# A fused two-layer decoder step: causal attention in two rounds of four heads, the second with its scores as three products of halves

## The chip, the cores and the metric

The kernel runs as one program on the eight NeuronCores of one Trainium2 chip. A small input tells each core its role. Core 0 computes the whole prompt of 1024 tokens through the first layer and the last 128 tokens of its output; cores 2, 7 and 4 do the same for the first 896, 768 and 512 tokens and write the rest of the output; cores 1, 5 and 6 take the sample group; core 3 has no work. The cores don't wait for each other. The time is device microseconds of the slowest core, which is core 0.

Each core has five engines with a queue each: TensorE (PE, with its weight loads shown as PEld), VectorE (DVE), ScalarE (ACT), GpSimd (POOL) and SyncE (SP, which here only issues DMAs). They meet through semaphores alone.

## The reference

Layer 0 projects the tokens to a gated linear attention (GLA) and to a latent attention (MLA) side by side, and adds both to the residual through one output projection. Layer 1 is a gated recurrence. What the change touches is the causal softmax attention of the MLA on the prompt: 1024 queries, 8 heads, 96 values of a query or key and 64 of a value vector for each head.

```python
def blk(args):                       # one block of 128 queries
    qi, bi = args
    s = jnp.einsum('bqhd,bkhd->bhqk', qi, k, preferred_element_type=F32)
    qpos = bi * qb_size + jnp.arange(qb_size)
    s = jnp.where(kpos[None, :] <= qpos[:, None], s, -jnp.inf)
    p = jax.nn.softmax(s, axis=-1)
    return jnp.einsum('bhqk,bkhd->bqhd', p.astype(v.dtype), v)
...
o_b = attend(q, k, v).reshape(B, T, MLA_VW) * jax.nn.silu(g_b)
```

All of it is float32. `k` and `q` come out of projections and a norm per head.

## The kernel before

Core 0 goes through blocks of code one after another, with all engines meeting between two: `norm_project_even` (input projection and GLA), `mla_heads` (queries, keys and values of the heads), `prompt_attention`, `finish_even` (output projection of layer 0), and `recur_and_out` (layer 1). The change is in `prompt_attention`; all its core 0 instructions carry names that begin with `l_`.

**Products.** A product of two float32 tiles is one matmul in the program; the trace shows it as two records with a weight load each. In most other stages the kernel avoids that: each factor is split into a high part of the type float32r (ACT copies it, `split_high`, line 192) and a low part, the rest (DVE subtracts, `split_low`, line 197), and the product is taken as three float32r matmuls, high with high, high with low and low with high, each of which is one record. The scores of the attention (line 989), its transposes (line 1299), its values (line 1316) and its denominators (line 1322) are float32 before the change.

**Units.** Queries come in 8 tiles of 128 tokens, numbered 0 to 7; tile i sees (i+1)*128 keys. A unit is a tile with as many heads as fill 1024 scores a query: one head in tiles 4 to 7, two in tiles 2 and 3, four in tiles 0 and 1 (the table `HEADS`). "(3, 2)" is tile 3 with the heads from 2 on. `attention_units` lists the 44 units: tile 6, then 7, 5, 4, 3, 2, 1, 0, each tile with all its eight heads. The first two units' scores and maxima are made by `mla_heads`.

**What is done for a unit n**, with the wait in front of it:

- PE, `score`: a matmul for each head and each 512 keys into one of two score buffers. It waits until ACT has used up unit n-2 (`exped`).
- DVE, `biggest_scores`: adds the causal mask to the diagonal block (line 998), takes the maximum over the keys (999) and negates it (1000), after `scored`.
- ACT: one exponential for each head (line 1363) from the scores into `pr`, which also sums the denominators, after `maxed`.
- PE, `turn`: transposes each block of 128 keys into `pt`, four blocks to each of two buffers, after `exped`.
- ACT and DVE take turns to copy the groups of up to four blocks into `prT` (lines 1372 and 1409).
- DVE: reciprocal of the denominators (1402); POOL spreads them over a diagonal matrix (line 1344).
- PE, `value`: products with V into `po`, and `c.ones` with the diagonal for the denominators, for a group of units (two units of one head, or one unit of more). There are two buffers `po`, and the group g waits until DVE has weighed group g-2.
- DVE, `weigh`: two multiplications for a group (1391, 1392) into `big`, after `valued`.

Each engine's queue goes from n to n, and the order within it is written out by hand. Here it is called slot n. On PE slot n is score(n+1), turn(n), and the values of those groups that are due. On DVE it is biggest(n+1), the reciprocal and the copies of n, and the weighing of groups whose values ended in slot n-1. On ACT it is the exponentials of n, then the copies of n. SP loads gates, the GLA output and the first output weights at the block's start and then does nothing.

Of the kernel before, what the change touches and what calls it, by code (L numbers as in the profile page):

```python
# [968 lines left out]

HEADS = (4, 4, 2, 2, 1, 1, 1, 1)  # L970


def attention_units(tiles):
# [9 lines left out]

def score_unit(pe, ps, QT, KT, i, h):

    for e in range(HEADS[i]):
        for a in range(0, (i + 1) * P, 512):
            w = min(512, (i + 1) * P - a)
            mm = pe.matmul(scores_of(ps, i)[:, e, a:a + w], QT[:, h + e, i * P:(i + 1) * P], KT[:, h + e, a:a + w],  # L989
                           start=True, stop=True)  # L990
    return mm


# [220 lines left out]

def prompt_attention(c, d, big, QT, KT, VB, gbT, s, causal, mx, out_w):

# [3 lines left out]
    units = attention_units(TILES)  # L1220
    N = len(units)
    blocks = [[(h + e, j) for e in range(HEADS[i]) for j in range(i + 1)] for i, h in units]
    parts, order = [[] for _ in units], []
# [23 lines left out]
    with ExitStack() as ctx:  # L1247
# [10 lines left out]
        turned, kept_act, kept_dve = c.sem("p_turned"), c.sem("p_kept_act"), c.sem("p_kept_dve")  # L1258
        valued, weighed = c.sem("valued"), c.sem("weighed")

        def heads(n):
# [12 lines left out]
        with nc.Block() as block:  # L1274
# [10 lines left out]
            def _(pe):  # L1285
                def score(n):
                    i, h = units[n]
                    if n >= 2:
                        pe.wait_ge(exped, n - 1)
                    score_unit(pe, s[n % 2], QT, KT, i, h).then_inc(scored, 1)  # L1290

# [63 lines left out]
            def _(act):  # L1355
                for n, (i, h) in enumerate(units):
# [2182 lines left out]
def prompt_program(nc, d, tag, seq, own, spare=()):  # L3539

    with ExitStack() as outer:
# [13 lines left out]
        with ExitStack() as layer:  # L3555
            constants_of = constants_in_sbuf(c, d, layer)
            with ExitStack() as even:
                with ExitStack() as m:
# [21 lines left out]
                    causal = c.sb(m, "causal", [P, P])  # L3580
                    mx = c.sb(m, "score_maxima", [P, TILES * HM])
                    QT = c.sb(m, "QT", [QKD, HM, SEQ])
                    KT = c.sb(m, "KT", [QKD, HM, SEQ])
# [3 lines left out]
                    with ExitStack() as place:  # L3587
                        xl_odd = c.sb(place, "x_odd_low", [P, KC, SEQ], F32R, "right")
                    big = c.sb(both, "big", [P, KC, SEQ], F32, "right")
                    first = c.sb(both, "wu0", [P, KC, P], F32, "right"), c.sb(both, "wg0", [P, KC, P], F32, "right")  # L3590

# [8 lines left out]
                    gbT = c.sb(m, "gbT", [P, HM // 2, SEQ])  # L3600
                    prompt_attention(c, d, big, QT, KT, VB, gbT, score_ps, causal, mx, out_w)

# [194 lines left out]
```

## Time and profile before

| | |
|---|---|
| three runs, median (lowest to highest) | 840.64 us (838.88 to 841.6) |
| the profiled execution, its own time | 838.04 us |
| span of core 0 in it; the next longest, core 2's | 836.1 us; 754.8 us |
| PE busy in the span | 781.7 us (93%), 4444 records |
| DVE, ACT, POOL busy | 478.1 us (57%), 419.1 us (50%), 169.3 us (20%) |
| all score records, line 989 (192) | 74.4 us |
| all transposes, line 1299 (288) | 39.9 us |
| all value records, line 1316 (576) | 41.1 us |

The profiled execution took 1.9 us more than core 0's span, and 0.3% less than the median of the three runs. A record's duration on PE has a modelled end and overlaps the next record's; what a row of PE work really takes is read from its start to the start of the next row. Bracketed text at the end of a row is the idle time of its engine just before it, and who ended it.

### The profile page before, as it was taken

To read this page: it belongs to the slowest core of one execution; us is meant where nothing else is said; L and a number is where in the kernel's file an instruction comes from. 1 tells how busy PE (TensorE), PEld (TensorE's weight loads), DVE (VectorE), ACT (ScalarE), POOL (GpSimd) and SP (SyncE) were. 2 spreads that over 40 slices of the span, in tenths; PEclk is the share of its full clock that TensorE was granted. 3 is DMA by queue.
4 is the path that set the end of the run, shared out by engine and by line. 5 is a ranking of instruction groups with operands and counts; after the bars stand their busy time and mean duration, and the time that the engine had idled before them with its cause. 6 is when DMAs were issued, how large, how long until landed. Compare 5 with 4: busy or idle time off the path is not lost. (4 is left out here: it accounts for less than half of the span.)

```text
span 836.1 us, 11552 instructions; the slowest of 8 cores (30.5 to 836.1 us)
## 1 busy us (share of the span) xinstructions
PE 781.7 (93%) x4444; PEld 620.6 (74%) x4444; DVE 478.1 (57%) x768; ACT 419.1 (50%) x661; POOL 169.3 (20%) x186
## 2 busy tenths in 40 slices
PE   5999999998999878997999998979999899999996
PEld 3878899776777777896667766758888688887872
DVE  5441212266355545997666666763324477789982
ACT  5431124576111353666544554543324459999990
POOL 2510000000122221333113122422100223252200
PEclk9999999999999997999999999989999999999999
DMA  8933223213122373000700000047222553121240
GB/s 290 319 55 64 55 72 108 76 38 110 64 67 82 101 234 76 20 13 5 248 1 2 1 1 2 2 134 219 73 79 76 154 139 98 53 72 55 75 178 29
DMA packets 69010, 74.03 MB, mean 89 GB/s; under 512 B 5442, under 2 KB 53714, under 8 KB 68946
## 3 DMA queue, kind: packets, MB, share of 16 engines
q1 hardware_dynamic: 64050, 66.32, 26.7%
q10 hardware_dynamic: 4896, 6.89, 2.3%
q8 instruction: 36, 0.59, 0.3%
q14 instruction: 28, 0.23, 0.1%
HBM read 58.23 MB, written 14.96 MB: 88 GB/s over the span
## 5 line engine op out<-in xcount | busy, mean ns | idle before, releaser
L786 PE MATMUL l_pz<-l_w_even_high,l_x_even_high 128*128 128x512 f32 (+2 forms) x256 | 95.9, 375 | 13.5 <-DVE l_w_even_low L197 12.3
L2815 PE MATMUL l_rg_u<-l_x_odd_high,l_rg_w_parts 128*128 128x512 f32 x320 | 102.4, 391 | 3.3 <-DVE l_x_odd_low L197 3.3
L786 PE MATMUL l_pz<-l_w_even_low,l_x_even_high 128*128 128x512 f32 (+2 forms) x256 | 93.2, 364 | 0.0
L786 PE MATMUL l_pz<-l_w_even_high,l_x_even_low 128*128 128x512 f32 (+2 forms) x256 | 93.2, 364 | 0.0
L989 PE MATMUL l_scores<-l_KT,l_QT 96*128 96x512 f32 (+3 forms) x192 | 74.4, 515 | 1.8 <-ACT l_KT L1141 1.8
L2815 PEld LDWEIGHTS l_rg_u<-l_x_odd_high,l_rg_w_parts 128*128 128x128 f32 x320 | 60.1, 188 | 16.8 <-DVE l_x_odd_low L197 4.0
L786 PEld LDWEIGHTS l_pz<-l_w_even_high,l_x_even_high 128*128 128x128 f32 x256 | 49.2, 192 | 23.1 <-DVE l_x_even_low L197 10.1
L2815 PE MATMUL l_rg_u<-l_x_odd_low,l_rg_w_parts 128*128 128x512 f32 x160 | 62.5, 391 | 0.0
L1344 POOL TENSOR_SCALAR l_att_diag<-l_ident,l_att_rden 128x128 f32<-128x128 f32 x64 | 37.7, 602 | 118.6 <-DVE l_att_rden L1402 116.1
L1363 ACT ACTIVATE l_pr<-l_scores,l_score_maxima 128x896 f32<-128x896 f32 (+7 forms) x64 | 47.0, 738 | 20.9 <-DVE l_score_maxima L1000 20.1
L197 DVE TENSOR_TENSOR l_w_even_low<-l_w_even,l_w_even_high 128x512 fp32r<-128x512 f32 (+2 forms) x40 | 23.5, 619 | 55.6 <-ACT l_w_even_high L192 55.5
L786 PEld LDWEIGHTS l_pz<-l_w_even_high,l_x_even_low 128*128 128x128 f32 x256 | 49.1, 192 | 6.2
L786 PEld LDWEIGHTS l_pz<-l_w_even_low,l_x_even_high 128*128 128x128 f32 x256 | 49.4, 193 | 5.6
L989 PEld LDWEIGHTS l_scores<-l_KT,l_QT 96*128 96x128 f32 x192 | 32.3, 191 | 28.1 <-issue 26.7
L1372 ACT ACTIVATE l_prT<-l_att_pt 128x512 f32<-128x512 f32 x43 | 25.7, 597 | 53.8 <-PE l_att_pt L1299 53.8
L192 ACT ACTIVATE l_w_even_high<-l_w_even 128x512 fp32r<-128x512 f32 (+2 forms) x40 | 21.7, 570 | 57.4 <-PE l_pz L766 34.9
L1299 PEld LDWEIGHTS l_att_pt<-l_ident,l_pr 128*128 128x128 f32 x288 | 33.8, 142 | 18.9 <-ACT l_pr L1363 11.4
L999 DVE TENSOR_REDUCE l_score_maxima<-l_scores 128x1 f32<-128x896 f32 (+7 forms) x44 | 45.3, 1031 | 1.5
L1299 PE MATMUL l_att_pt<-l_ident,l_pr 128*128 128x128 f32 x288 | 39.9, 277 | 5.7 <-ACT l_pr L1363 5.7
L1316 PE MATMUL l_att_po<-l_prT,l_VB 128*64 128x128 f32 x576 | 41.1, 280 | 3.1 <-DVE l_big L1392 3.1
L998 DVE TENSOR_TENSOR l_scores<-l_scores,l_causal 128x128 f32<-128x128 f32 (+2 forms) x44 | 15.8, 360 | 46.2 <-PE l_scores L989 46.0
L3436 DVE SCALAR_TENSOR_TENSOR l_rg_xc<-l_up,l_rg_vecs,l_rg_xc 128x1024 f32<-128x1024 f32 x30 | 38.7, 1288 | 6.1 <-ACT l_rg_cb L3335 5.1
(288 smaller groups left out, 1757.4 us busy)
## 6 DMA issues: line engine op xcount, KB each, us to landing
l_w_even<-in_w_in_even SPq DMA_DIRECT2D x24, 256.0 KB, 3.3
l_out_w_raw<-in_w_out_even SPq DMA_DIRECT2D x8, 512.0 KB, 4.9
l_out_res<-in_x_p SPq DMA_DIRECT2D x8, 512.0 KB, 4.3
mid_l_x_mid<-l_out_y SPq DMA_DIRECT2D x8, 512.0 KB, 2.9
l_out_w_raw<-in_w_in_odd SPq DMA_DIRECT2D x7, 512.0 KB, 6.2
l_qm<-in_x_p SPq DMA_DIRECT2D x6, 512.0 KB, 8.7
l_out_w_late<-in_w_out_odd SPq DMA_DIRECT2D x3, 1024.0 KB, 13.3
l_x_even_low_space<-mid_l_cqk SPq DMA_DIRECT2D x8, 320.0 KB, 5.0
```

What stands on the lines that cost most here:

```text
L192: return act.activation(high, whole, ACT.Copy)
L197: return dve.tensor_tensor(low, whole, high.bitcast(F32), ALU.subtract)
L786: mm = pe.matmul(z[:, 0, 0:n], x[:, k, i * P:(i + 1) * P], w[:, m % PARTS, 0:n], start=(k == 0 and part == 0), stop=(k == KC - 1 and part ...
L989: mm = pe.matmul(scores_of(ps, i)[:, e, a:a + w], QT[:, h + e, i * P:(i + 1) * P], KT[:, h + e, a:a + w], start=True, stop=True)
L999: c.dve_steps(dve, dve.tensor_reduce(mx[:, at], scores, X, ALU.max))
L1299: mm = pe.transpose(pt[at % 2][:, b - lo, :], pr[:, n % 2, b * P:(b + 1) * P], c.ident[:, :])
L1316: mm = pe.matmul(out[w, p, :], VB[:, j, head * VD:(head + 1) * VD], prT[:, n % 4, b, :], start=(j == 0), stop=(j == i), skip_group_check=True)
L1344: last = pool.tensor_scalar(diag[:, g % 2, e, :], c.ident[:, :], rden[:, m:m + 1], None, ALU.mult)
L1363: ex = act.activation(pr[:, n % 2, e * L:(e + 1) * L], heads(n)[:, e, :], ACT.Exp, bias=mx[:, m:m + 1], accum_out=den[:, m:m + 1])
L1372: act.activation(prT[:, n % 4, lo:hi, :], pt[at % 2][:, 0:hi - lo, :], ACT.Copy).then_inc(kept_act, 1)
L2815: mm = pe.matmul(out, w[:, k, :], x[:, k, ts], start=(k == 0 and part == 0), stop=(k == KC - 1 and part == 2))
L3436: last = dve.scalar_tensor_tensor(out=out_, in0=up[:, k:k + SEQ], scalar=vecs[:, n, k:k + 1], in1=out_, op0=ALU.mult, op1=ALU.add)
```

## The change

The units come in two rounds: all tiles with heads 0 to 3, then all tiles with heads 4 to 7. The number of units stays 44, 22 in each round. The scores of the second round are made from halves: `split_score_unit` (line 1007 of the new file) does the three float32r products where `score_unit` did one float32 product. The halves of heads 4 to 7 are made in the first round, in 16 pieces of 96 x 512 values (8 of the keys, 512 tokens of one head each; 8 of the queries, one tile with four heads each), at most one a slot: ACT makes the high half behind its copies, DVE the low half behind its maxima. The tables `pieces_of` and `made_by` say which piece comes in which slot, and up to which piece PE must wait. `KT_high` gets space of its own; `QT_high` takes that of the queries of heads 0 to 3 once they are used, and the low halves take the place of the wholes, so the names `l_QT_low` and `l_KT_low` in the new program stand for several of these.

Within a slot, PE now does turn(n), score(n+2), values; DVE does the reciprocal and copies of n, weighing, biggest(n+2), and then the low half.

```diff
 def attention_units(tiles):
-    order = [tiles - 2, tiles - 1] + list(reversed(range(tiles - 2)))
-    return [(i, h) for i in order for h in range(0, HM, HEADS[i])]
+    units = []
+    for of in range(0, HM, FIRST_HEADS):
+        order = list(reversed(range(tiles)))
+        if of == 0:
+            order[0:2] = reversed(order[0:2])
+        units += [(i, h) for i in order for h in range(of, of + FIRST_HEADS, HEADS[i])]
+    return units
...
+def split_score_unit(pe, ps, QT, KT, i, h):
+    (qh, ql), (kh, kl) = QT, KT
+    for e in range(HEADS[i]):
+        for a in range(0, (i + 1) * P, 512):
+            w = min(512, (i + 1) * P - a)
+            for part, (x, y) in enumerate(((qh, kh), (qh, kl), (ql, kh))):
+                mm = pe.matmul(scores_of(ps, i)[:, e, a:a + w], x[:, h + e, i * P:(i + 1) * P], y[:, h + e, a:a + w],
+                               start=(part == 0), stop=(part == 2))
+    return mm
...
+                    pe.wait_ge(qk_low, made_by[n])
+                    split_score_unit(pe, s[n % 2], (QT_high, QT_low), (KT_high, KT_low[:, FIRST_HEADS:, :]), i,
+                                     h - FIRST_HEADS).then_inc(scored, 1)
...
                 for n in range(N + 2):
-                    if 1 <= n < N - 1:
-                        score(n + 1)
                     if n < N:
                         turn(n)
+                    if n + 2 < N:
+                        score(n + 2)
                     for g, some, ends in slots[n]:
                         value(g, some, ends)
...
+                    for _, piece in pieces_of[n]:
+                        whole, high, _ = piece_at(piece)
+                        split_high(act, high, whole).then_inc(qk_high, 1)
...
                 for n in range(N + 3):
-                    if 1 <= n < N - 1:
-                        biggest(n + 1)
...
+                    if n + 2 < N:
+                        biggest(n + 2)
+                    for k, piece in pieces_of[n] if n < N else ():
+                        whole, high, low = piece_at(piece)
+                        dve.wait_ge(qk_high, k + 1)
+                        split_low(dve, low, whole, high).then_inc(qk_low, 1)
```

PE before, where tile 4 goes over into tile 3 (`l_att_pt` are transposes, `l_att_po` with `l_prT` values, with `l_att_diag` denominators; the first two rows end tile 4's last group, and `l_scores1`, `l_att_po0` and the like name one of two buffers):

```order
L1316 MATMUL l_att_po1<-l_prT,l_VB 64x128 x6
L1322 MATMUL l_att_po1<-l_att_diag,l_ones 64x128 x2
L1316 MATMUL l_att_po0<-l_prT,l_VB 64x128 x8
L1322 MATMUL l_att_po0<-l_att_diag,l_ones 64x128 x2
L989 MATMUL l_scores1<-l_KT,l_QT 128x512 x2
L1299 MATMUL l_att_pt0<-l_ident,l_pr 128x128 x4
L1299 MATMUL l_att_pt1<-l_ident,l_pr 128x128 x4
L1316 MATMUL l_att_po1<-l_prT,l_VB 64x128 x8
```

PE after, the same place in the first round:

```order
L995 MATMUL l_scores1<-l_KT,l_QT 128x384 x2
L1373 MATMUL l_att_po1<-l_prT,l_VB 64x128 x6
L1379 MATMUL l_att_po1<-l_att_diag,l_ones 64x128 x2
L1373 MATMUL l_att_po0<-l_prT,l_VB 64x128 x8
L1379 MATMUL l_att_po0<-l_att_diag,l_ones 64x128 x2
L1356 MATMUL l_att_pt0<-l_ident,l_pr 128x128 x4
L1356 MATMUL l_att_pt1<-l_ident,l_pr 128x128 x2
L995 MATMUL l_scores0<-l_KT,l_QT 128x256 x4
L1373 MATMUL l_att_po1<-l_prT,l_VB 64x128 x8
```

The scores moved from between a slot's values and the next slot's transposes to between the transposes and the values of one slot, so that they now precede tile 4's last values here, and follow the transposes ahead of the last row.

ACT before, at the last small units (a row of `l_pr` is a unit's exponentials, a row of `l_prT` a copy):

```order
L1363 ACTIVATE l_pr,l_den<-l_scores1,l_score_maxima 128x384 x2
L1372 ACTIVATE l_prT<-l_att_pt0 128x512
L1363 ACTIVATE l_pr,l_den<-l_scores0,l_score_maxima 128x256 x4
L1372 ACTIVATE l_prT<-l_att_pt0 128x512
L1363 ACTIVATE l_pr,l_den<-l_scores1,l_score_maxima 128x256 x4
```

ACT after, at the first round's last units, (1, 0) and (0, 0), and the first of the second, (7, 4):

```order
L192 ACTIVATE l_QT_low<-l_QT 96x4x128
L1420 ACTIVATE l_pr,l_den<-l_scores0,l_score_maxima 128x256 x4
L1429 ACTIVATE l_prT<-l_att_pt0 128x512
L192 ACTIVATE l_QT_low<-l_QT 96x4x128
L1420 ACTIVATE l_pr,l_den<-l_scores1,l_score_maxima 128x128 x4
L1429 ACTIVATE l_prT<-l_att_pt0 128x512
L192 ACTIVATE l_QT_low<-l_QT 96x4x128
L1420 ACTIVATE l_pr,l_den<-l_scores0,l_score_maxima 128x1024
```

A high half stands between the copy of one unit and the exponentials of the next, in 16 of the first round's 22 slots; the second round has none.

## Rows read from the trace of the kernel before

**Rows 1.** Core 0 by stretches: length, busy PE, PEld, DVE, ACT, POOL, clock, DMA.

```profile
396.55:549.36 152.81, 146.59 (x1168) 101.26 (x1169) 100.53 (x267) 75.32 (x169) 41.04 (x66) 0.99 0.11 35
514.55:517.96 3.41, 3.41 (x10) 2.08 (x10) 0.86 (x2) 0.00 (x0) 0.00 (x0) 0.50 0.00 0
```

**Rows 2.** Timeline of PE, a slot of tile 7: start, us, row.

```profile
432.93 1.99 PE L989 MATMUL l_scores<-l_KT,l_QT 96*128 96x512 f32 x4
434.75 1.04 PE L1299 MATMUL l_att_pt<-l_ident,l_pr 128*128 128x128 f32 x8
435.72 1.09 PE L1316 MATMUL l_att_po<-l_prT,l_VB 128*64 128x128 f32 x16
```

**Rows 3.** Timeline of PE, scores and transposes of tile 0, and the row after.

```profile
541.65 1.16 PE L989 MATMUL l_scores<-l_KT,l_QT 96*128 96x128 f32 x8
542.65 0.60 PE L1299 MATMUL l_att_pt<-l_ident,l_pr 128*128 128x128 f32 x4
543.18 1.09 PE L1316 MATMUL l_att_po<-l_prT,l_VB 128*64 128x128 f32 x16
```

**Rows 4.** Timeline of PE in `mla_heads`, float32r products 512 wide.

```profile
381.67 0.39 PE L1106 MATMUL l_scores<-l_head_w_high,l_latents_turned_high 128*128 128x512 f32 x1
381.90 0.40 PE L1106 MATMUL l_scores<-l_x_even_high,l_latents_turned_high 128*128 128x512 f32 x1
```

**Rows 5.** Timeline of PE on core 7, float32r products 256 wide.

```profile
560.19 0.28 PE L3219 MATMUL i_rg_z<-i_x_odd_low,i_rg_w_parts 128*128 128x256 f32 x1
560.31 0.40 PE L3219 MATMUL i_rg_z<-i_x_odd_high,i_rg_w_parts 128*128 128x256 f32 x2
```

**Rows 6.** PE's waits in the attention, 396 to 552 us: total, times, longest.

```profile
PE l_att_pt L1299 <- ACT l_pr L1363: 5.7, 5, 2.8
PE l_att_po L1316 <- DVE l_big L1392: 3.1, 2, 2.4
```

**Rows 7.** Timeline of PE, then of DVE, at PE's longest wait.

```profile
509.64 1.04 PE L1299 MATMUL l_att_pt<-l_ident,l_pr 128*128 128x128 f32 x8
513.06 1.09 PE L1316 MATMUL l_att_po<-l_prT,l_VB 128*64 128x128 f32 x16 [2.38 <-DVE l_big L1392]
...
509.84 0.43 DVE L998 TENSOR_TENSOR l_scores<-l_scores,l_causal 128x256 f32<-128x256 f32 x1 [2.47 <-PE l_scores L989]
...
512.62 0.29 DVE L1392 TENSOR_TENSOR l_big<-l_att_po,l_att_gr 128x128 f32<-128x128 f32 x1
```

**Rows 8.** Timeline of ACT and PE, units 0 to 2.

```profile
396.56 0.98 PE L1299 MATMUL l_att_pt<-l_ident,l_pr 128*128 128x128 f32 x7 [2.78 <-ACT l_pr L1363]
397.25 0.60 ACT L1372 ACTIVATE l_prT<-l_att_pt 128x512 f32<-128x512 f32 x1 [0.75 <-PE l_att_pt L1299]
397.74 1.00 ACT L1363 ACTIVATE l_pr<-l_scores,l_score_maxima 128x896 f32<-128x896 f32 x1
...
398.89 0.98 PE L1299 MATMUL l_att_pt<-l_ident,l_pr 128*128 128x128 f32 x7
...
401.88 0.98 PE L1299 MATMUL l_att_pt<-l_ident,l_pr 128*128 128x128 f32 x7 [0.51 <-ACT l_pr L1363]
```

**Rows 9.** Timeline of PE and DVE, slots of tile 6.

```profile
408.92 0.93 PE L1299 MATMUL l_att_pt<-l_ident,l_pr 128*128 128x128 f32 x7
...
412.19 0.93 PE L1299 MATMUL l_att_pt<-l_ident,l_pr 128*128 128x128 f32 x7
412.39 0.30 DVE L998 TENSOR_TENSOR l_scores<-l_scores,l_causal 128x128 f32<-128x128 f32 x1 [0.61 <-PE l_scores L989]
```

**Rows 10.** High and low halves by group: ns minimum, median, maximum.

```profile
L192 ACT ACTIVATE l_w_even_high<-l_qk x8: 613/613/631, 8.6 to 14.7; 128x512 fp32r<-128x512 f32 x8
L197 DVE TENSOR_TENSOR l_w_even_low<-l_qk,l_w_even_high x8: 678/682/2389, 9.3 to 16.2; 128x512 fp32r<-128x512 f32 x8
```

**Rows 11.** Timeline of ACT, first and last of (1, 0)'s exponentials.

```profile
533.58 0.47 ACT L1363 ACTIVATE l_pr<-l_scores,l_score_maxima 128x256 f32<-128x256 f32 x1 [1.10 <-DVE l_score_maxima L1000]
...
535.29 0.21 ACT L1363 ACTIVATION_READ_ACCUMULATOR l_pr<-l_scores,l_score_maxima 128x1 f32 x1
```

More of the change, by code:

```diff
@@ L970 @@
 HEADS = (4, 4, 2, 2, 1, 1, 1, 1)
+FIRST_HEADS = HM // 2
 def attention_units(tiles):
-    order = [tiles - 2, tiles - 1] + list(reversed(range(tiles - 2)))
-    return [(i, h) for i in order for h in range(0, HM, HEADS[i])]
+    units = []
[5 more added lines that the diff above has]
+    return units
 def scores_of(ps, i):
@@ L991, in score_unit, with score_pieces @@
     return mm
+def split_score_unit(pe, ps, QT, KT, i, h):
[7 more added lines that the diff above has]
+    return mm
+def score_pieces(units, tiles, seq):
+    later = len(units) // 2
+    pieces = [(later + e * (later // FIRST_HEADS > 1) // 2, 0, ("K", e, slice(a, min(a + 512, seq))))
+              for e in range(FIRST_HEADS) for a in range(0, seq, 512)]
+    for i in reversed(range(tiles)):
+        mine = [n for n, (j, _) in enumerate(units) if j == i]
+        pieces.append(([n for n in mine if n >= later][0], [n for n in mine if n < later][-1], ("Q", i, slice(i * P, i * P + P))))
+    pieces.sort(key=lambda piece: piece[0:2])
+    of, made_by, placed = [[] for _ in units], [0] * len(units), 0
+    for n in range(len(units)):
+        for piece in [piece for piece in pieces if piece[1] <= n][:1 if tiles > 6 else 2]:
+            assert piece[0] >= n + 3
+            of[n].append((placed, piece[2]))
+            pieces.remove(piece)
+            placed += 1
+            for m, (i, _) in enumerate(units):
+                if m >= later and (piece[2][0] == "K" or i == piece[2][1]):
+                    made_by[m] = placed
+    assert not pieces
+    return of, made_by
 def biggest_scores(c, dve, ps, causal, mx, i, h):
@@ L1212, in mla_heads, with prompt_attention @@
     c.retire(first_sem)
-def prompt_attention(c, d, big, QT, KT, VB, gbT, s, causal, mx, out_w):
+def prompt_attention(c, d, big, QT, KT, KT_high, lows, VB, gbT, s, causal, mx, out_w):
     first_sem = len(c.own)
@@ L1221, in prompt_attention @@
     N = len(units)
+    pieces_of, made_by = score_pieces(units, TILES, SEQ)
+    QT_parts, KT_low = lows
+    QT_high, QT_low = (QT_parts[:, of:of + FIRST_HEADS, :] for of in (0, FIRST_HEADS))
     blocks = [[(h + e, j) for e in range(HEADS[i]) for j in range(i + 1)] for i, h in units]
@@ L1259, in prompt_attention, with piece_at @@
         valued, weighed = c.sem("valued"), c.sem("weighed")
+        qk_high, qk_low = c.sem("att_qk_high"), c.sem("att_qk_low")
+        def piece_at(piece):
+            what, which, at = piece
+            if what == "K":
+                return KT[:, FIRST_HEADS + which, at], KT_high[:, which, at], KT_low[:, FIRST_HEADS + which, at]
+            return QT[:, FIRST_HEADS:, at], QT_high[:, :, at], QT_low[:, :, at]
         def heads(n):
@@ L1289, in score @@
                         pe.wait_ge(exped, n - 1)
-                    score_unit(pe, s[n % 2], QT, KT, i, h).then_inc(scored, 1)
+                    if h < FIRST_HEADS:
+                        score_unit(pe, s[n % 2], QT, KT, i, h).then_inc(scored, 1)
+                        return
+                    pe.wait_ge(qk_low, made_by[n])
+                    split_score_unit(pe, s[n % 2], (QT_high, QT_low), (KT_high, KT_low[:, FIRST_HEADS:, :]), i,
+                                     h - FIRST_HEADS).then_inc(scored, 1)
                 def turn(n):
@@ L3581, in prompt_program @@
                     mx = c.sb(m, "score_maxima", [P, TILES * HM])
+                    with ExitStack() as place:
+                        lows = [c.sb(place, name + "_low", [QKD, HM, SEQ], F32R) for name in ("QT", "KT")]
                     QT = c.sb(m, "QT", [QKD, HM, SEQ])
@@ L3589, in prompt_program @@
                     big = c.sb(both, "big", [P, KC, SEQ], F32, "right")
+                    with ExitStack() as place:
+                        KT_high = c.sb(place, "KT_high", [QKD, FIRST_HEADS, SEQ], F32R, "right")
                     first = c.sb(both, "wu0", [P, KC, P], F32, "right"), c.sb(both, "wg0", [P, KC, P], F32, "right")
```

2 lines of the change are left out of this document (1 added, 1 removed).

## The prediction

> **What bounds the kernel now.** The view of the cores comes first: core 0 sets the time with 836.1 us, and the next core has 80 us to spare (the table above), so only core 0's attention matters here. In the view by stretches the attention has PE busy for 146.6 of 152.8 us, while DVE and ACT are at 66% and 49% [rows 1]. That busy time has modelled ends, so the timeline of PE is read next, from start to start. In a slot of a one-head unit transposes, values and scores follow each other with no idle time in brackets [rows 2]: there the time is PE's own work, and a cheaper score shortens it. The waits of PE say where that is not so: after the start (2.8 us, before the first transposes) it waits 2.9 us in four places for exponentials and 3.1 us in two for the weighing [rows 6]. And in one stretch, just behind the longest of these waits, the granted clock is 0.50, which is 1.2 GHz instead of 2.4: 3.41 us that hold 1.7 us of work [rows 1]. So PE loses 6.0 + 1.7 = 7.7 us in the stretch; the rest is work. All that follows the attention starts behind a meeting of the engines, and I let it shift one for one.
>
> **The scores of heads 4 to 7.** Eight transposes take 0.97 us to the next row [rows 2], four take 0.53 [rows 3]: 0.11 each, and 0.10 that a change of operation costs. A float32 product 512 wide then takes (434.75 - 432.93 - 0.10) / 2 = 0.86 us [rows 2]. One 128 wide is (1.00 - 0.10) / 4 = 0.225 [rows 3]; between, I go by columns: 0.65 for 384, 0.43 for 256. A float32r matmul takes 0.23 us at 512 [rows 4] and 0.12 at 256 [rows 5], where start follows start, so 0.173 at 384; three of them are 0.69, 0.52 and 0.36. None 128 wide stands in the trace. By columns it would be 0.06; but each has its own weight load of 128 columns, and the transposes, 128 wide with such a load each, come 0.11 apart. I take that, three of them 0.32. The other end is a float32 product's 0.22 each.
>
> Second-round counts, from the units: each of four heads has 512 wide six times, 384, 256 and 128 twice each. So 24 x (0.86 - 0.69) + 8 x (0.65 - 0.52) + 8 x (0.43 - 0.36) - 8 x (0.32 - 0.225) = 4.1 + 1.0 + 0.6 - 0.8 = 4.9 us less. The 128-wide price alone moves this: 24 matmuls at 0.06 make it 6.0, at 0.22 it is 2.2.
>
> The change of types promises more by the Trainium skill: "FP8 and Floating Point Precision", under TensorE precision notes, says that true float32 takes four passes through the array, while reduced float32 is read with its low bits cut. Three passes for four would save a quarter. The records here say 0.69 for 0.86, a fifth, at the widest, and less below. On the 31 us that these scores take now the rule gives 7.8 us, the rows 4.9.
>
> **The waits that go.** The longest one [rows 7] comes from order alone. The value of tile 3's second group (PE, 513.06) needs the weighing of tile 4's last group (DVE, ends 512.9). DVE had that weighing behind biggest(n+1), and this behind scores that PE had put after two groups of values; DVE idled 2.47 us for them. In the new order the scores come before those values, so DVE does the maxima while PE does the values, and the weighing follows the copies of the next slot; it ends some 2.0 us after that slot's transposes start, PE needs it after transposes (0.75) and scores (1.8, four of 0.43 and the 0.10). The wait goes, here and at the same place in the second round, and the low clock behind it, 2.4 + 1.7 us. Of the four waits for exponentials, the second and third, at tile 1's two units, go in their present form and come back below; the last is the end of the pipeline.
>
> **What is new in the queues.** ACT gets 16 high halves of 0.61 us, DVE 16 low ones of 0.68 [rows 10], both ahead of the next unit's work. On ACT the loop from transposes to transposes is: the copy starts 0.69 after them, the exponential 0.49 behind the copy's start (ACT starts the next before the last one's end), and the next transposes 1.15 later, 2.33 in all [rows 8]. A half adds about 0.50, on the same footing: 2.83 against the shortest slot of tile 6, 3.27 [rows 9]. For tile 7 the slot and the loop are longer alike; for tile 5 and 4 I reckon 2.7 and 2.6 against slots of 2.9 and 2.6. So the high halves stay beside PE, except where the slot is short. On DVE the idle time before the mask is 0.61 in the fuller kind of slot [rows 9] and more in the other; a low half of 0.68 makes DVE late by 0.1 in one slot and it catches up in the next, and nobody waits for the low halves themselves before the second round. If that cover were gone, each piece would cost PE up to 0.50 + 0.68.
>
> New waits, worked out slot by slot:
> - Start. The second exponential stands behind the first half: unit 1's transposes come 0.5 late, unit 2's, which wait for maxima now, 0.34. With today's 0.51 there [rows 8] that is 0.85.
> - (1, 0) at the end of round one. Its four exponentials take 1.92 [rows 11]. Behind the copy and half of (2, 2) they end 0.69 + 0.49 + 0.50 + 1.92 = 3.6 after (2, 2)'s transposes start. PE has 0.75 of transposes, 1.0 of (0, 0)'s scores and 1.0 of values. Wait: 0.8.
> - The second round's first units. DVE comes out of the four-head units about 1.9 us late (their larger masks, weighings and three low halves), and the second slot there has no values on PE: 2.5 us of work against 1.84 until maxima and 1.2 for the exponential. Wait: 0.6.
> - End. (1, 4), (0, 4) in place of (1, 4), (0, 0), (0, 4). ACT now copies second groups, since (0, 0) has one group only and the parity turns: 1.2 + 0.6 + 1.5 us of exponentials against 2.0 of PE's work, 1.3, and 0.2 for POOL's diagonals.
> Together 0.85 + 0.8 + 0.6 + 1.3 + 0.2 = 3.75 us where 7.7 are now: 3.95 less. From below, all waits could go (7.7 less); from above see the second rival.
>
> **Sum.** 4.9 + 3.95 = 8.85 us. The profiled execution took 838.04 us, so 829.2; the median of the runs is 2.6 us above it, and as that is what will be measured I say 831.8 us.
>
> **Rivals.**
> *Narrow products cheaper, waits gone.* If PE goes by columns alone, the scores save 6.0, and with the waits at half of my new ones the sum is 6.0 + 5.8 = 11.8: 828.8. For it: 256 wide is already 0.12, near to columns. Against: the transposes' 0.11.
> *The waits move, and double.* The place where tile 4 goes over into tile 3 now comes twice. If weighing is still late there, the wait of 2.4 and the low clock's 1.7 come in each round, 8.2 us, beside the 3.75: 11.95 against 7.7. With 4.9 saved that is 0.6 less than now, 840.0. For it: small units stand in the middle of the attention now, and the loops over three engines are shortest there. Against: the new order takes DVE's idle 2.47 out.
> *Slower: the halves are in the way.* ACT's and DVE's queues are in order, and each piece stands ahead of the next unit's exponential or copies. If neither is covered, 16 x 1.18 = 18.9 us, less the 0.8 already counted at the start and at (1, 0): 831.8 + 18.1 = 849.9. It decides from where the ACT loop with a half exceeds the slot (0.44 us of room in tile 6) or DVE's lag is not made up. DVE's idle 0.61 against a low of 0.68 speaks for it, the next slot's idle time against.
>
> **How the numbers follow.** Forecast 0.70, first rival 0.10, second 0.12, third 0.08. The forecast's own ends: 128 wide at 0.22 gives 834.5, and with the new waits two thirds larger 837. The range 827.5 to 838 takes in the first rival and leaves out the last two. A difference under 0.3%, 2.5 us, can't be told from none here; the forecast and first rival lie outside of it, the second within. Faster 0.80, within 0.3% 0.13, slower 0.07.
>
> **What would show it.** In the new profile the products of line 1007 start 0.23 us apart at 512 wide; at 128 wide 0.06, 0.11 or 0.22 decides that price. PE's waits for `l_big` are gone, and no stretch at 0.50 lies inside the attention. Its waits for exponentials sit at units 1 and 2, (1, 0), (7, 6) and the end, under 4 us together. DVE's low halves run with no PE wait behind them. The attention, from first transposes to last denominators, takes 144 us, not 152.8. It would be wrong if PE idles in most first-round slots, or if the gain in the attention is given back behind it, by a longer low clock at the start of the output projection.

## The result and the profile after

The changed kernel takes 829.11 us, median of 5 runs (827.68 to 830.51), against 840.64 before: a ratio of 0.987, with a 95% interval of 0.985 to 0.989. The forecast was 831.8 in a range of 827.5 to 838. Single runs differ in part by the stretches at 0.50 that a run happens to hold: 3.41 us at half the clock hold 1.7 us of work. A run that is far longer than the others of its kernel at a lower clock is left out of every ratio; the profiled executions of runs 5 and 9 below are such runs (a clock of 0.81 for 157 and 146 us), and run 9's attention lies behind that time. For sizes of one or two microseconds I therefore read the attention in the traces, from the first transposes to the start of the last denominators, and take the medians for the verdict.

The profiled execution of the changed kernel took 827.68 us, its core 0 823.8. By stretches (length, busy PE, PEld, DVE, ACT, POOL, clock, DMA), up to the attention, the attention, and what follows:

```profile
0.00:395.40 395.40, 361.17 (x2024) 299.22 (x2024) 198.78 (x340) 165.91 (x279) 74.02 (x75) 0.98 0.32 98
395.40:537.73 142.33, 137.15 (x1216) 104.38 (x1216) 116.68 (x282) 76.52 (x185) 41.48 (x66) 1.00 0.12 38
537.73:823.80 286.07, 272.10 (x1255) 218.02 (x1252) 178.84 (x163) 177.98 (x213) 55.99 (x45) 0.98 0.34 105
```

The same of the kernel before, up to the attention, behind it, and a short stretch at 0.50 of the first part:

```profile
0.00:396.56 396.56, 363.06 (x2025) 301.25 (x2025) 199.01 (x340) 165.78 (x279) 72.29 (x75) 0.97 0.33 97
...
549.36:836.10 286.74, 272.03 (x1252) 218.09 (x1252) 178.53 (x162) 177.98 (x213) 55.96 (x45) 0.98 0.34 105
...
197.11:200.52 3.41, 3.00 (x7) 2.42 (x8) 2.76 (x5) 0.46 (x2) 0.00 (x0) 0.50 0.57 170
```

The attention was 152.8 us [rows 1] and is 142.3, with a clock of 1.00: 10.5 less. What follows it shifts as a whole, 286.7 and 286.1. The 1.2 us ahead of it are the stretch at 197.11, which the changed kernel's trace lacks.

PE's waits in the attention after, in all, against [rows 6], and the places of those behind the start (timeline of PE):

```profile
PE l_att_pt L1356 <- ACT l_pr L1420: 7.9, 9, 2.8
```

```profile
398.25 0.98 PE L1356 MATMUL l_att_pt<-l_ident,l_pr 128*128 128x128 f32 x7 [0.35 <-ACT l_pr L1420]
...
401.09 0.98 PE L1356 MATMUL l_att_pt<-l_ident,l_pr 128*128 128x128 f32 x7 [0.35 <-ACT l_pr L1420]
...
451.04 1.09 PE L1356 MATMUL l_att_pt<-l_ident,l_pr 128*128 128x128 f32 x8 [1.33 <-ACT l_pr L1420]
...
462.98 1.09 PE L1356 MATMUL l_att_pt<-l_ident,l_pr 128*128 128x128 f32 x8 [0.94 <-ACT l_pr L1420]
...
476.24 1.09 PE L1356 MATMUL l_att_pt<-l_ident,l_pr 128*128 128x128 f32 x8 [0.45 <-ACT l_pr L1420]
...
520.84 1.09 PE L1356 MATMUL l_att_pt<-l_ident,l_pr 128*128 128x128 f32 x8 [0.46 <-ACT l_pr L1420]
...
531.85 1.09 PE L1356 MATMUL l_att_pt<-l_ident,l_pr 128*128 128x128 f32 x8 [0.17 <-ACT l_pr L1420]
...
535.08 0.66 PE L1356 MATMUL l_att_pt<-l_ident,l_pr 128*128 128x128 f32 x4 [1.12 <-ACT l_pr L1420]
```

None is left for `l_big`. Eight waits for exponentials make 5.2 us: units 1 and 2, then (3, 2), (1, 0), (7, 6), (3, 6), and two at the end. The one of 1.33 at (3, 2) was not forecast.

The split scores (timeline of PE): a slot of tile 7 in round two, then part of (0, 4) with products 128 wide:

```profile
469.86 1.09 PE L1356 MATMUL l_att_pt<-l_ident,l_pr 128*128 128x128 f32 x8
470.71 0.47 PE L1007 MATMUL l_scores<-l_KT_high,l_QT_low 96*128 96x512 f32 x1
471.02 0.40 PE L1007 MATMUL l_scores<-l_KT_low,l_QT_low 96*128 96x512 f32 x1
471.26 0.62 PE L1007 MATMUL l_scores<-l_KT_high,l_QT_low 96*128 96x512 f32 x2
471.72 0.39 PE L1007 MATMUL l_scores<-l_KT_low,l_QT_low 96*128 96x512 f32 x1
471.95 0.40 PE L1007 MATMUL l_scores<-l_KT_high,l_QT_low 96*128 96x512 f32 x1
472.27 0.66 PE L1373 MATMUL l_att_po<-l_prT,l_VB 128*64 128x128 f32 x8
...
529.26 0.28 PE L1007 MATMUL l_scores<-l_KT_low,l_QT_low 96*128 96x128 f32 x1
529.37 0.39 PE L1007 MATMUL l_scores<-l_KT_high,l_QT_low 96*128 96x128 f32 x2
529.60 0.27 PE L1007 MATMUL l_scores<-l_KT_low,l_QT_low 96*128 96x128 f32 x1
```

Starts follow at 0.23 to 0.24 for 512 columns and at 0.11 for 128, as taken. The first product after the transposes takes 0.31, not 0.23, but eight transposes ahead of float32r scores take 0.85 to the next row. Transposes and scores of this slot are 2.41 us; with whole scores, in the kernel of the second experiment, the same unit's are 2.74:

```profile
468.25 1.09 PE L1356 MATMUL l_att_pt<-l_ident,l_pr 128*128 128x128 f32 x8
469.17 1.88 PE L995 MATMUL l_scores<-l_KT,l_QT 96*128 96x512 f32 x4
470.99 0.66 PE L1373 MATMUL l_att_po<-l_prT,l_VB 128*64 128x128 f32 x8
```

That is 0.33 for two products, against 0.34 forecast.

### The profile page after: what moved, and what is told of

Its sections match the earlier page's. It is cut to its first block and busy times, and to the rows that moved or that the text cites. A ratio compares the mean times of both kernels' runs of the same rounds, so it can differ in the third digit from the quotient of the medians.

```text
span 823.8 us, 11702 instructions; the slowest of 8 cores (30.5 to 823.8 us)
## 1 busy us (share of the span) xinstructions
PE 770.4 (94%) x4492; PEld 621.6 (75%) x4492; DVE 494.3 (60%) x784; ACT 420.4 (51%) x677; POOL 171.5 (21%) x186
## 5 line engine op out<-in xcount | busy, mean ns | idle before, releaser
L786 PE MATMUL l_pz<-l_w_even_high,l_x_even_high 128*128 128x512 f32 (+2 forms) x256 | 95.4, 373 | 13.6 <-DVE l_w_even_low L197 12.5
L1429 ACT ACTIVATE l_prT<-l_att_pt 128x512 f32<-128x512 f32 (+3 forms) x43 | 22.7, 528 | 61.4 <-PE l_att_pt L1356 61.4
L1356 PEld LDWEIGHTS l_att_pt<-l_ident,l_pr 128*128 128x128 f32 x288 | 30.7, 140 | 17.1 <-ACT l_pr L1420 11.6
L1373 PEld LDWEIGHTS l_att_po<-l_prT,l_VB 128*64 128x64 f32 x576 | 30.7, 136 | 12.8 <-issue 10.9
L93 POOL TENSOR_TENSOR l_rqk<-l_rqk,l_mhalf 128x8 f32<-128x8 f32 x16 | 27.9, 1754 | 50.0 <-DVE l_rqk L1236 49.4
L995 PE MATMUL l_scores<-l_KT,l_QT 96*128 96x512 f32 (+3 forms) x96 | 34.5, 487 | 1.8 <-ACT l_KT L1182 1.8
```

Source lines behind the costliest of these rows:

```text
L93: return pool.tensor_tensor(x, x, self.mhalf[0:x.shape[0], :].broadcast_to(list(x.shape)), ALU.pow)
L786: mm = pe.matmul(z[:, 0, 0:n], x[:, k, i * P:(i + 1) * P], w[:, m % PARTS, 0:n], start=(k == 0 and part == 0), stop=(k == KC - 1 and part ...
L1356: mm = pe.transpose(pt[at % 2][:, b - lo, :], pr[:, n % 2, b * P:(b + 1) * P], c.ident[:, :])
L1373: mm = pe.matmul(out[w, p, :], VB[:, j, head * VD:(head + 1) * VD], prT[:, n % 4, b, :], start=(j == 0), stop=(j == i), skip_group_check=True)
```

## The experiments

All were timed against the kernel before on their own chip. "Attention" is the length in the trace; "low clock" is what stretches at 0.50 cost in it. At the start that is how much longer units 0 and 1 took (from the first transposes to those of unit 2) than in a trace without one: 5.32 us, or 5.69 with halves in the first two slots; these hold waits of 0.51 and 0.70 for exponentials. Elsewhere each stretch of 3.41 us counts 1.7.

```
kernel                                       median   ratio (95%)             attention  low clock  without
before                                       840.64                            152.8      1.7        151.1
the change                                   829.11   0.987 (0.985 to 0.989)   142.3      -          142.3
1 new slot order alone                       830.07   0.989 (0.986 to 0.991)   145.1      1.0        144.1
2 rounds and slots, whole scores             834.14   0.993 (0.991 to 0.995)   146.0      -          146.0
3 the change with the old slot order         843.14   1.003 (1.0005 to 1.005)  158.9      6.2        152.7
4 as 2, halves made and not used             835.18   0.994 (0.992 to 0.997)   148.0      1.2        146.9
5 the change, late halves                    831.35   0.988 (0.986 to 0.991)   (a clock of 0.81 in most of it)
6 the change, tiles 3 to 0 last              826.45   0.984 (0.981 to 0.986)   139.8      -          139.8
7 as 6, late halves                          825.71   0.983 (0.981 to 0.985)   139.3      -          139.3
8 as 7, whole scores                         830.43   0.990 (0.987 to 0.992)   144.1      -          144.1
9 the change, POOL's split moved             829.26   0.984 (0.981 to 0.986)   141.9      1.0        140.9
10 as 9, late halves                         829.85   0.985 (0.982 to 0.987)   143.4      1.7        141.7
11 as 1, POOL's split moved                  833.33   0.991 (0.989 to 0.993)   145.0      -          145.0
12 as 2, POOL's split moved                  832.20   0.992 (0.989 to 0.995)   146.0      1.4        144.6
```

**1. The new slot order alone.**

```
-                    if 1 <= n < N - 1:
-                        score(n + 1)
                     if n < N:
                         turn(n)
+                    if n + 2 < N:
+                        score(n + 2)
```

(and `biggest` the same way on DVE, which leaves DVE's order of work as it was).

> The kernel before with the new order of a slot alone: PE transposes unit n, then scores unit n+2, then does the values; DVE takes the maxima of unit n+2 behind the weighing. Units stay in the old order, every score is one float32 product, no halves are made. My theory of the 11.5 us that the change gained: some 4.9 for the scores, 4.1 for the wait for the weighing and the low clock behind it, and some 2.5 that I did not forecast, which I lay to cheaper changes of operation on PE. By it this kernel has no PE wait for l_big, no stretch at 0.50 inside the attention, and comes out at 836.5 us (840.6 - 4.1); if the cheaper changes of operation come from the order of the slot, at 834 to 835. Rival, the order is worth nothing by itself and all comes from the products of halves: 840.6. Rival, the order alone is the whole gain beyond the forecast of the scores: 834.

It came to 830.07, better than the whole scale I gave it: without the low clock the attention goes from 151.1 to 144.1, by 7.0, beside the 1.7 of low clock that is gone. PE's waits, and the start of unit 4 and of unit 30 in this kernel; then unit 30's in the kernel before (unit 4's there stands in [rows 9], 408.92):

```profile
PE l_att_pt L1299 <- ACT l_pr L1363: 3.7, 3, 2.8
PE l_att_po L1316 <- DVE l_big L1392: 0.9, 2, 0.7
```

```profile
408.84 0.87 PE L1299 MATMUL l_att_pt<-l_ident,l_pr 128*128 128x128 f32 x6
...
492.82 0.77 PE L1299 MATMUL l_att_pt<-l_ident,l_pr 128*128 128x128 f32 x5
```

```profile
494.51 0.71 PE L1299 MATMUL l_att_pt<-l_ident,l_pr 128*128 128x128 f32 x5
```

The wait for `l_big` falls from 3.1 to 0.9, that for exponentials behind the start from 2.9 to 0.9, and POOL's of 0.2 is gone: 4.4. But 0.5 of it is not gained. The low clock at the start of this trace makes PE late and covers unit 2's wait of 0.51. In run 11's trace, which has the same order and no low clock, that wait stands as before, and the 144.1 holds it:

```profile
401.24 0.98 PE L1299 MATMUL l_att_pt<-l_ident,l_pr 128*128 128x128 f32 x7 [0.51 <-ACT l_pr L1363]
```

So 3.9 of the 7.0 are waits, and the other 3.1 are in the slots. Units 4 to 29 hold the same work in both, no wait, and take 85.59 us before and 83.98 here: 1.61 in 26 slots, 0.04 to 0.05 each in tile 7 and up to 0.15 in tile 4. The rest, 1.5, is mostly in the slots of the smaller tiles. In tile 7 it is a change of operation: eight transposes took 0.97 ahead of values [rows 2] and take 0.93 ahead of scores, as in the fence of experiment 2's kernel above (468.25 to 469.17, 0.92).

**2. Rounds and slots, whole scores.** The halves and their products are gone; `score_unit` serves all heads.

```
-    pieces_of, made_by = score_pieces(units, TILES, SEQ)
+    pieces_of, made_by = [[] for _ in units], None
-                    if h < FIRST_HEADS:
+                    if h < HM:
```

> The changed kernel with its two rounds and its new order of a slot, but every score one float32 product and no halves made. Against the changed kernel this takes away the products of halves and the work of making the halves; against the kernel before with the new slot order it adds the two rounds. My theory: the scores are worth 4.9 us, so 834.0 us (829.1 + 4.9), with the waits of the changed kernel at (1, 0) and (7, 6) smaller by up to 1 us: 833 to 834. Rival, the products of halves also make the next change of operation cheaper (transposes followed by float32r scores took 0.85 us to the next row, by float32 scores 0.93): then 835.5 to 836. Rival, the products pay little net because the halves cost what they gain: 829 to 831.

834.14: the products of halves, with their halves, are worth 5.0 us by the medians and 3.7 by the traces. But this kernel is slower than the new slot order alone: the two rounds cost 1.9 us of attention. So the new slot order does most of what the change does, the rounds give part of it back, and the products of halves pay for that and more.

**3. The change with the old slot order.** The opposite of the first, in the changed kernel: `score(n + 1)` ahead of `turn(n)`.

> The changed kernel with the old order of a slot: PE's scores of unit n+1 ahead of unit n's transposes, DVE's maxima of n+1 at the head of its slot. Rounds, halves and products of halves stay. My theory: the wait for the weighing at the passage from tile 4 to tile 3 comes back in each round (2.4 us twice), with a low clock behind one or both (1.7 each), so 829.1 + 4.8 + 1.7 to 3.4 = 835.6 to 837.3 us. Rival, the wait came from eight heads in one round and the two rounds alone take it away: 829 to 830. Rival, halves at the end of DVE's slot now meet maxima that PE waits for in every slot: over 840.

843.14, slower than before, and worse than I said. PE's waits, two of them (timeline of PE), and the two stretches at 0.50 there:

```profile
PE l_att_pt L1356 <- ACT l_pr L1420: 10.2, 9, 2.8
PE l_att_po L1373 <- DVE l_big L1452: 4.4, 2, 2.3
```

```profile
465.30 1.09 PE L1373 MATMUL l_att_po<-l_prT,l_VB 128*64 128x128 f32 x16 [2.06 <-DVE l_big L1452]
...
541.90 1.98 PE L1373 MATMUL l_att_po<-l_prT,l_VB 128*64 128x128 f32 x16 [2.33 <-DVE l_big L1452]
```

```profile
466.75:470.16 3.41, 3.41 (x10) 2.59 (x10) 0.00 (x0) 0.00 (x0) 0.00 (x0) 0.50 0.00 0
541.84:545.25 3.41, 3.35 (x24) 3.05 (x25) 0.58 (x2) 0.01 (x1) 0.08 (x1) 0.50 0.00 0
```

The wait for the weighing stands in each round, with a low clock behind it: the forecast's second rival, "the waits move, and double", which rounds and halves without the new slot order would have made true. Against the change that is 4.4 us for `l_big`, 2.3 more for exponentials, 3.1 for the order of the slots (run 1) and 6.2 of low clock, 16.0 of the 16.6 between the two attentions. The time lies where I put the rival with waits in every slot, but there are waits in eight places besides these two, not in every slot.

**4. Halves made and not used.** As 2, but the 16 high and 16 low halves are made in their places, into space that nothing reads; two more waits on ACT and DVE guard that space.

```
-                return KT[...], KT_high[:, which, at], KT_low[:, FIRST_HEADS + which, at]
+                return KT[...], KT_high[:, which, at], KT_high[:, which, at]
```

> Two rounds, new slot order, every score one float32 product, and the 16 high halves on ACT and 16 low halves on DVE made in their places but written to spare space and not used. Against the same kernel without them (the run on two rounds) this is the price of making the halves alone. My theory: they lie beside PE but for the start and (1, 0), so 0.5 to 1.3 us above that kernel. Rival, they are in the way (the forecast's slower case): 10 to 19 us above. Rival, nothing at all, the waits at the start and at (1, 0) are there without them: within 0.3 us.

835.18, 1.0 above 2; in the traces 146.9 against 146.0. It is 0.37 at the start and 0.5 ahead of (1, 0), where PE's denominators take 1.32 to the next row against 0.82. The halves lie beside PE, as forecast; they are not in the way.

**5. Late halves.** Nothing in the first two slots, and query tiles 2, 1, 0 in slots of tiles 7 and 6 of round two.

```
+        late = {2: later + 4, 1: later + 5, 0: later + 6}
+        pieces = [(last, max(first, 2 if at[0] == "K" else late.get(at[1], 0)), at) ...]
```

> The changed kernel with the halves placed later: none in the first two slots (the keys from the third slot on), and those of query tiles 2, 1 and 0 in slots of tile 7 and 6 of round two in place of the slots of tile 3 to 0 at the end of round one. Theory: the waits at units 1 and 2 (0.35 us each) and part of those at (1, 0) and (7, 6) come from halves standing ahead of an exponential or of maxima; then this is 0.7 to 1.5 us faster than the changed kernel: 827.6 to 828.4. Rival: the waits there come from the small units in the middle alone (the kernel in two rounds without halves still waits 4.0 us for exponentials, the changed kernel 5.1): 828.4 to 829.1.

831.35, ratio 0.988 against the change's 0.987: no gain that can be measured. Its trace holds a clock of 0.81 over all but the first 11 us of the attention and says nothing on the waits; run 7 and run 10 do.

**6. Tiles 3 to 0 last.** Only tiles 7 to 4 in two rounds; the small tiles follow once, with eight heads. The high halves of their queries get space of their own, here and in the next two.

```
+        order = list(reversed(range(wide, tiles)))
...
+    return units + [(i, h) for i in reversed(range(wide)) for h in range(0, HM, HEADS[i])]
```

> The changed kernel with only the units of tiles 6, 7, 5 and 4 in two rounds (heads 0 to 3, then 4 to 7); tiles 3 to 0 follow once, with all eight heads in the old order, so that no small unit stands in the middle. New slot order, halves and products of halves as in the changed kernel, one half in each of the first 16 slots. Theory: the small units in the middle are what two rounds cost (in the traces the attention with two rounds and whole scores took 146.0 us, the one with the new slot order alone 145.1 with 1.7 of low clock in it, so 2.6 more at the full clock). Then this is 2.6 us faster than the changed kernel: 826.5. Rival: the cost of the rounds is chance of the clock before and behind the attention: 828.5 to 829.5. Rival: halves of keys in slots of tile 5 and 4, where the queues have least room, turn into waits: over 830.

826.45, where 826.5 was expected, attention 139.8. The number is right, and the reason that I gave for it was mostly wrong, as runs 9 and 12 show.

**7. The same with late halves**, and **8. that with whole scores.**

> As the run before it, with the halves placed where queues have room: none in the first two slots nor in those of tile 4, the query tiles 5 to 0 in slots of tile 7 and 6 of round two. Theory: the new slot order alone took 830.1 us; the products of halves take 4.9 off, the halves cost 0.3, so 825.5 us, and its attention 138.8 us at the full clock. Rival, halves are hidden wherever they stand: the same as the run before it within 0.5 us.

> As the run before it, but every score one float32 product and no halves made. Against it this is the price of products of halves with their halves, free of the small units in the middle: by my theory 4.6 us more, 830.1 us, the same as the new slot order alone in the old order of units. Rival, the products gain less than 3 us net once no wait is in their way: 828.5 or less. If the order of heads itself costs (heads 0 to 3 of tile 4 ahead of heads 4 to 7 of tile 7), it is near the 834.1 of the kernel in two full rounds.

825.71 and 830.43. This pair is the cleanest price of the products with their halves: 4.7 us by the medians, 139.3 against 144.1 by the traces, so 4.8. Run 8 is as long as the new slot order alone, 144.1: this order of heads costs nothing. Run 7 beats both kernels: 13.6 us under the kernel before on its chip (839.33), a ratio of 0.983 against the change's 0.987, two intervals that still touch at 0.985, and 3.0 us less attention than the change.

**9. POOL's split moved.** In the changed kernel DVE's negation of two maxima of (3, 2), which is on the way to the exponential that PE waits for at 451.04, takes 1.96 us where others take 0.17. Timeline of DVE and of POOL there, then the same operations in the kernel before, where the negation is of one maximum:

```profile
447.55 1.96 DVE L1041 TENSOR_SCALAR l_score_maxima<-l_score_maxima 128x2 f32<-128x2 f32 x1
...
447.13 2.35 POOL L197 TENSOR_TENSOR l_out_w_ahead_low<-l_out_w_raw,l_out_w_ahead_high 128x1024 fp32r<-128x1024 f32 x1
```

```profile
455.15 0.15 DVE L1000 TENSOR_SCALAR l_score_maxima<-l_score_maxima 128x1 f32<-128x1 f32 x1
...
454.11 2.36 POOL L197 TENSOR_TENSOR l_out_w_ahead_low<-l_out_w_raw,l_out_w_ahead_high 128x1024 fp32r<-128x1024 f32 x1
```

The negation ends with POOL's subtraction, at 449.5 both. POOL's piece is tied to the eighth group of heads; in the old order of units that is in tile 7, in the new one it is the last of tile 4, and the tile 3 units behind it have two heads each.

```
-    split_at = [len(groups) // 4 + 2 * k for k in range(out_w.ahead)]
+    split_at = [(16 if TILES > 7 else len(groups) // 4) + 2 * k for k in range(out_w.ahead)]
```

> The changed kernel with one thing moved: POOL's split of a piece of output weights (a copy of 1.04 us and a subtraction of 2.35) stands behind the diagonals of the second group of tile 6 in round two (units 24 and 25) in place of those of the last group of tile 4 in round one. In the changed kernel DVE's negation of the maxima of unit (3, 2), 128x2, stands 1.96 us where others take 0.17, from 447.55, while POOL's subtraction runs from 447.13 to 449.48, and PE waits 1.33 us for the exponential behind it at 451.04. Theory: DVE is held by POOL's subtraction; moved to where the negation is 128x1 (0.15 us beside the same subtraction in the kernel before), nothing is held, that wait goes and the attention takes 141.0 us in place of 142.3; 827.8 us in place of 129.1 behind the hundreds, that is 829.1. Rival: the wait is that of small units, as at (1, 0), and stays with another cause: 142.3 and 829.1.

The wait is gone and the attention takes 140.9 us, 141.0 expected (where the expectation says "129.1 behind the hundreds" it means the change's 829.1; and by the table of groups the edit puts the split behind the first pair of tile 6 in round two, units 26 and 27, not 24 and 25). The ratio is 0.984 against the change's 0.987, two intervals that overlap: the trace shows the gain, the times alone would not, and run 12 shows it again. In this kernel a negation of one maximum stands beside the subtraction and takes 0.15 us:

```profile
503.32 0.15 DVE L1041 TENSOR_SCALAR l_score_maxima<-l_score_maxima 128x1 f32<-128x1 f32 x1
...
502.74 2.38 POOL L197 TENSOR_TENSOR l_out_w_ahead_low<-l_out_w_raw,l_out_w_ahead_high 128x1024 fp32r<-128x1024 f32 x1
```

**10. The same with late halves.**

> The run before it, and the halves placed late as well (none in the first two slots, those of query tiles 2, 1 and 0 in tile 7's and 6's slots of round two). Theory: 0.37 us at the start and 0.5 at (1, 0) come from halves, so its attention takes 140.1 us against 141.0, 826.9 us. Rival: POOL's subtraction, in a slot of tile 6 with a half on DVE close by, holds the half, which has two inputs, and the gain is lost: 141 to 142.

The rival came true. The attention takes 141.7 us, 0.8 more than run 9. One of the late low halves now meets POOL's subtraction (DVE, POOL, then PE's wait for the copy behind):

```profile
493.26 2.88 DVE L197 TENSOR_TENSOR l_QT_low<-l_QT,l_QT_low 96x512 fp32r<-96x512 f32 x1
...
493.21 2.38 POOL L197 TENSOR_TENSOR l_out_w_ahead_low<-l_out_w_raw,l_out_w_ahead_high 128x1024 fp32r<-128x1024 f32 x1
...
496.94 0.74 PE L1359 MATMUL l_att_pt<-l_ident,l_pr 128*128 128x128 f32 x5 [1.24 <-DVE l_prT L1470]
```

**11. The new slot order alone, with POOL's split moved behind tile 4.** Only `split_at` of run 1 is changed, to 15.

> The kernel before with the new slot order alone, and POOL's split moved to stand behind the diagonals of the last group of tile 4 (units 30 and 31), where the changed kernel has it, so that DVE's negation of two maxima of tile 3 comes while POOL subtracts. No rounds, no halves. Theory: the hold is of DVE's 128x2 negation by POOL, whatever else the kernel does: that negation takes near 2 us in place of 0.17, PE waits 1.0 to 1.4 us at unit (3, 2), and the attention takes 145.1 to 145.5 us without a low clock at its start (144.1 without the hold). Rival: the hold needs the halves or the rounds: 0.17 us and no wait.

The hold is there without rounds and without halves (DVE, POOL, PE), and the attention takes 145.0 us, 0.9 more than run 1:

```profile
499.38 1.95 DVE L1000 TENSOR_SCALAR l_score_maxima<-l_score_maxima 128x2 f32<-128x2 f32 x1
...
498.95 2.34 POOL L197 TENSOR_TENSOR l_out_w_ahead_low<-l_out_w_raw,l_out_w_ahead_high 128x1024 fp32r<-128x1024 f32 x1
...
502.86 0.33 PE L1299 MATMUL l_att_pt<-l_ident,l_pr 128*128 128x128 f32 x1 [0.89 <-ACT l_pr L1363]
```

**12. Rounds and whole scores, with POOL's split moved.** The edit of run 9 in run 2.

> The kernel with two rounds, the new slot order and whole scores, with POOL's split of output weights moved to the second group of tile 6 in round two. It tells what two rounds cost: in the traces the attention with rounds took 146.0 us, without small units in the middle 144.1. Theory: 1.4 of these 2.0 us are the hold of DVE by POOL, which the new order of units brought to unit (3, 2), and only 0.6 are small units: the attention takes 144.6 us, with no PE wait before the transposes of (3, 2). Rival, the cost is that of the small units, as I expected of the run with tiles 3 to 0 last: 145.6 to 146.0 us.

144.6, as expected: of the 1.9 us that two rounds cost, 1.4 are the hold. The 0.5 that is left against run 8, which has rounds, whole scores and no small units in the middle (144.1), is those small units. My reason for run 6, that small units were the cost, was wrong by the share of the hold.

## Why the prediction held, and where it did not

The time lies in the range, 2.7 us under the forecast; by the two profiled executions the change gives 10.4, against 8.85. The attention's 10.5, by the steps of the forecast:

- *Scores of heads 4 to 7: 4.9 less.* Run 7 against run 8 gives 4.8 in the traces with the halves in it, and the unit above 0.33 for 0.34. The prices hold, the 128-wide one too; the price of the first product after a change, 0.08 more, was missing, and the 0.08 that the transposes ahead of it save balances it. By the rule of passes in the Trainium skill ("FP8 and Floating Point Precision", TensorE precision notes) it would have been 7.8; the measurement decides for the rows.
- *The longest wait and the low clock behind it go: 2.4 + 1.7.* Both are gone, and run 3 shows that order alone held them.
- *New waits: 3.75.* The start is 0.70 for 0.85, (1, 0) 0.94 for 0.8, (7, 6) 0.45 for 0.6, the end 1.3 for 1.5; (3, 6) brought 0.46 that I did not see, and no run was made for its cause. That is 3.8. The step that failed is the list of places: the fifth, 1.33 at (3, 2), is POOL's hold, which I did not look for, and so PE's waits are 5.2 us and not under 4. The waits and the low clock save 6.2 + 1.7 - 5.2 = 2.7, not 3.95.
- *What moves is not costed.* I priced the exchange of scores and values on PE at nothing but waits. Run 1 shows 3.1 us of gain in the slots, which is the largest error of the sum and covers the hold. Of the two waits at tile 1, 0.61 and 0.40, the swap alone leaves one of 0.25: alone it gains 8.7 us of attention, where I gave it 4.1 and some.
- *Halves beside PE.* 0.9 us in run 4, the start and (1, 0), where they had been counted. The third rival did not come.
- *Nothing is given back behind the attention.* So it was.

4.9 + 2.7 + 3.1 = 10.7 for the 10.5. That the forecast came so near owes something to luck, two errors of opposite sign: 3.1 of gain that I missed, and 1.2 of waits that I took for gone.

The hold had a sign in the rows that I quoted. [Rows 10] give the low halves a median of 682 ns and a longest of 2389. I took the median and did not ask for the longest: at 12.07 us in the kernel before, a low half of DVE runs beside a multiplication of POOL, which has two inputs too (DVE's row merges it with the half before it):

```profile
11.47 2.99 DVE L197 TENSOR_TENSOR l_w_even_low<-l_qk,l_w_even_high 128x512 fp32r<-128x512 f32 x2
...
11.86 2.04 POOL L359 TENSOR_TENSOR l_head_w_high_space<-l_head_w_high_space,l_ln_even 128x1024 f32<-128x1024 f32 x1 [11.43 <-DMA l_head_w_high_space<-in_xT_p]
```

## What to carry to other kernels

Before trusting a large rewrite, run its smallest edit alone: here four exchanged lines on PE do most of the work, and the rounds that the products of halves need cost some of it back. When an order of units changes, look at all that hangs on a unit's number, also on engines with time to spare: POOL's piece stayed at the eighth group and met other work there. Of a group of instructions ask for the longest as well as the median; one that is three times as long as the rest has a cause.

## What the runs showed of the hardware

- DVE stands beside some of POOL's instructions, for some shapes only. Negations of two maxima in SBUF stood until POOL's subtraction was done (1.96 and 1.95 us for 0.17), a low half with two SBUF inputs too (2.88 for 0.68), a negation of one maximum not at all (0.15). The Trainium skill, "SBUF — State Buffer", Who interferes with whom, says that a DVE instruction which uses two ports on one tensor, or has two SBUF inputs against a GpSimd instruction that reads SBUF, waits for the whole of a GpSimd instruction that came first. Beside POOL's subtraction the trace agrees: the negations end within 0.04 us of it, the half 0.55 behind it, which is near its own length. The Trainium skill, "VectorE: DVE Perf Modes", Mode 2×_2P, gives that two-port mode to one source and a destination in SBUF whose outermost dimension above one is even, or odd and equal for both. A negation of two maxima has such a dimension and that of one has none, which would fit the hold; that the negations ran in this mode is not shown by any run here.
- Which of POOL's instructions runs counts as well. The same negation of two maxima is not held by a diagonal, which is a multiplication of one tensor by a value per partition. In the changed kernel one starts 0.29 us into a diagonal of 0.60 and takes 0.17 (the row of POOL holds two diagonals):

```profile
454.92 0.17 DVE L1041 TENSOR_SCALAR l_score_maxima<-l_score_maxima 128x2 f32<-128x2 f32 x1
...
454.63 1.52 POOL L1401 TENSOR_SCALAR l_att_diag<-l_ident,l_att_rden 128x128 f32<-128x128 f32 x2 [3.17 <-PE l_att_po L1379]
```

  By that rule of the Trainium skill a negation that uses two ports would have waited for the diagonal too; here it did not, and the measurement decides. POOL's spans are rough, and why the diagonal does not hold it is open.
- On PE what an operation costs depends on the one behind it: eight transposes take 0.97 us to the next row ahead of values, 0.93 ahead of float32 scores and 0.85 ahead of float32r ones. Why is not shown by any run here.
- A float32r product 128 wide is as long as a transpose, 0.11 us, twice what its columns alone would make of 0.23 for 512.
